# Stick-breaking attention: another order of the three exponential/logarithm steps across the chunk pipeline

## The chip, the cores and the metric

One Trainium2 chip; the program runs on 8 cores, each with its own two prompt sequences and one sample stream, no traffic between cores. The metric is the device time in microseconds of the slowest core, in the median of the runs. PE is the matrix engine (TensorE), ACT the ScalarE, DVE the VectorE, POOL the GpSimd, SP the SyncE.

## The reference

A one-layer encoder with an attention branch and a pooling branch. What the change touches is the attention, in which each score's weight is its sigmoid times the product of (1 - sigmoid) of all later keys:

```python
z = einsum('bqhd,bkhd->bhqk', q, k) * (SB_HEAD_DIM ** -0.5)
mask = kpos[None, :] < qpos[:, None]
log_beta = log_sigmoid(z)
log_1m = where(mask, log_beta - z, 0.0)
after = cumsum(log_1m, axis=3, reverse=True) - log_1m
a = where(mask, exp(log_beta + after), 0.0)
out = einsum('bhqk,bkhd->bqhd', a, v)
```

Prompt: 16 sequences of 2048 tokens, width 1024, 8 heads of 128. Sample: 8 streams of 64 new tokens after 4096 cached ones. Around it: RMSNorm and one input projection before, gates, two branch projections, the output projection and a last RMSNorm behind. All inputs and outputs are float32; the kernel multiplies in bfloat16.

## The kernel before

Each core runs, for each of its two sequences, stage 1 (norm, projection, attention, head by head) and stage 2 (pooling branch, merging, output projection). The second sequence's stage 1 also holds the sample stream. So there are 16 calls of `attention`, one for a head.

**Chunks.** A head is cut into blocks of 512 queries; for each, the key blocks of 128 are walked from the diagonal back to the first. One pair is a chunk: scores lie keys by queries in one PSUM bank. In the first four chunks of each block of queries, those on the diagonal, only 128, 256, 384 and 512 columns are left, and a mask is added; all later ones have 512 columns. A prompt head has 4 + 8 + 12 + 16 = 40 chunks, numbered 0 to 39 here. In the second sequence five more follow: the sample's own 64 columns (chunk 40) and four groups of eight cached key blocks, 8 x 64 columns each (chunks 41 to 44).

**What happens to chunk s.**
- QK(s) (line 399, and 403 for the mask): scores into bank ZB[s mod 3]. Three banks take turns.
- E(s) (line 414): ACT, exp of the scores, PSUM to a float32 buffer (two of these).
- SP(s) (line 416): ACT, ln(1 + E), that is softplus, to a bfloat16 buffer (three).
- B(s): PE adds two products to the same bank: negtri times SP(s) (line 429), the sum over keys inside the block, and negones times the running sum of the blocks before (line 437; not in the first chunk of a block of queries). DVE adds SP(s) to the running sum (line 450), into the other one of a pair of buffers.
- AT(s) (line 466): ACT, exp of the bank, PSUM to bfloat16 (three). It is the last reader of the bank.
- AV(s) (line 476): PE, value block times AT(s), summed in a bank of its own. After the last chunk of a block DVE multiplies by the gate (line 700).

**Extras.** Between the chunks lies the next head's projection, cut in items of 4 matmuls of 512 columns or 8 of 256, each followed by DVE copies out of PSUM (32 items a head; two more for the sample). After the 16th and the 32nd, 8 transposes of keys follow (line 570) that wait for a DVE copy. In the second sequence four items of 8 transposes of cached keys come first (line 625); their data comes by a DMA that POOL issues at the start of the head's code (line 616), behind the last items' POOL copy (line 606) of the head before. The last head of a sequence has no projection items. Items are spread evenly over all but the last three steps, so of 37 steps of a prompt head five have none (counting from 0: steps 7, 14, 22, 29 and 36).

**Order.** Every operation is appended to its engine's queue in the order of the Python calls, and each engine works its queue strictly in that order. `Prog.op` derives the waits: a reader waits for the last writer, a writer for the last writer and all readers since. So QK(s), which writes bank s mod 3, waits for AT(s-3), which read it. The loop over steps (lines 490 to 509) thus fixes the order on each engine. Before, ACT has E(s), SP(s), AT(s-1), and PE has B(s-1), QK(s+1), AV(s-2), then the extra. Between two heads ACT applies Silu to the next head's gate (line 634), with a table load before and after.

Of the kernel before, what the change touches and what calls it, by code (L numbers as in the profile page):

```python
# [130 lines left out]
def build_nc(NSEQ=2, T=2048, PAST=4096, DS=64, MTOK=1024, with_sample=True):  # L131
# [45 lines left out]
    ar = Arena(16512)  # L177
# [58 lines left out]
    psF = [nc.alloc_psum_tensor("psF%d" % i, [128, 512], F32) for i in range(7)]  # L236
# [9 lines left out]
    def nxt(name, n):  # L246
        v = rot.get(name, 0)
        rot[name] = v + 1
        return v % n

    def mm(out, lhsT, rhs, start, stop, reads, writes, skip=False):
        pg.op("pe", lambda e: e.matmul(out, lhsT=lhsT, rhs=rhs, start=start, stop=stop, skip_group_check=skip),  # L252
              reads=reads, writes=writes)
# [131 lines left out]
    def attention(chunks, gate_fn, extra=()):  # L385
        S = len(chunks)
        st = [dict() for _ in range(S)]
        pair_cur = [0]
        extra = list(extra)
        nextra = len(extra)  # L390
        done_extra = [0]

        def stageA1(i):
            c = chunks[i]
            z = ZB[nxt("ZB", 3)]
            st[i].update(z=z)
            K, n, a0, qn = c["K"], c["n"], c["a0"], c["qn"]
            for g, (kT_ap, kres, _, _) in enumerate(c["groups"]):
                mm(psF[z][0:K, a0 + g * qn:a0 + (g + 1) * qn], kT_ap, c["q"], g == 0, True,
                   reads=[kres] + c["qres"], writes=[("ps", z)], skip=g > 0)  # L400
            if c["diag"]:
                dn = c["dn"]
                mm(psF[z][0:K, a0:a0 + dn], ident_bf[0:K, 0:K], maskneg[0:K, 0:dn], False, True,
                   reads=["ident_bf", "maskneg"], writes=[("ps", z)], skip=True)

        def stageA2(i):
            c = chunks[i]
            z = st[i]["z"]
            er = nxt("E", 2)
            sr = nxt("SP", 3)  # L410
            st[i].update(sr=sr)
            K, n, a0, qn = c["K"], c["n"], c["a0"], c["qn"]
            zap = psF[z][0:K, a0:a0 + n]
            pg.op("act", lambda e: e.activation(out=Eb[er][0:K, a0:a0 + n], in_=zap, func=AF.Exp),  # L414
                  reads=[("ps", z)], writes=[("E", er)])
            pg.op("act", lambda e: e.activation(out=SPb[sr][0:K, a0:a0 + n], in_=Eb[er][0:K, a0:a0 + n], func=AF.Ln, bias=1.0),  # L416
                  reads=[("E", er)], writes=[("SP", sr)])

        def stageB(i):
            c = chunks[i]  # L420
            z, sr = st[i]["z"], st[i]["sr"]
            ar_ = nxt("AT", 3)
            st[i]["ar"] = ar_
            K, n, a0, qn = c["K"], c["n"], c["a0"], c["qn"]
            G = len(c["groups"])
            zap = psF[z][0:K, a0:a0 + n]
            cur = st[i]["pair"] * 2 + c["acc"]
            oth = st[i]["pair"] * 2 + 1 - c["acc"]
            mm(zap, negtri[0:K, 0:K], SPb[sr][0:K, a0:a0 + n], False, True, reads=["negtri", ("SP", sr)],
               writes=[("ps", z)], skip=True)  # L430
            if c["carry"]:
                if G == 1 and c["diag"]:
                    dn_ = c["dn"]
                    mm(psF[z][0:K, a0 + dn_:a0 + n], negones[:, 0:K], SPacc[cur][:, a0 + dn_:a0 + n], False, True,
                       reads=["negones", ("SPacc", cur)], writes=[("ps", z)], skip=True)
                elif G == 1:
                    mm(zap, negones[:, 0:K], SPacc[cur][:, a0:a0 + qn], False, True,
                       reads=["negones", ("SPacc", cur)], writes=[("ps", z)], skip=True)
                else:
                    mm(zap.rearrange("p (g q) -> p g q", g=G), negones[:, 0:K],  # L440
                       SPacc[cur][:, a0:a0 + qn].unsqueeze(1).to_broadcast([128, G, qn]), False, True,
                       reads=["negones", ("SPacc", cur)], writes=[("ps", z)], skip=True)
            for g2 in range(G - 1):
                ng = G - 1 - g2
                mm(psF[z][0:K, a0 + (g2 + 1) * qn:a0 + G * qn].rearrange("p (g q) -> p g q", g=ng), negones[:, 0:K],
                   SPb[sr][:, a0 + g2 * qn:a0 + (g2 + 1) * qn].unsqueeze(1).to_broadcast([128, ng, qn]), False, True,
                   reads=["negones", ("SP", sr)], writes=[("ps", z)], skip=True)
            if not c["last"]:
                if G == 1:
                    pg.op("dve", lambda e: e.tensor_tensor(out=SPacc[oth][0:K, a0:a0 + n], in0=SPacc[cur][0:K, a0:a0 + n],  # L450
                                                            in1=SPb[sr][0:K, a0:a0 + n], op=ALU.add),
                          reads=[("SPacc", cur), ("SP", sr)], writes=[("SPacc", oth)])
                else:
                    assert G in (2, 4, 8) and a0 == 0
                    t0_ = nxt("SPtmp", 2)
                    w = G * qn // 2
                    pg.op("dve", lambda e, w=w: e.tensor_tensor(out=SPtmp[t0_][:, 0:w], in0=SPb[sr][:, 0:w], in1=SPb[sr][:, w:2 * w], op=ALU.add),
                          reads=[("SP", sr)], writes=[("SPtmp", t0_)])
                    while w > qn:
                        w //= 2  # L460
                        pg.op("dve", lambda e, w=w: e.tensor_tensor(out=SPtmp[t0_][:, 0:w], in0=SPtmp[t0_][:, 0:w], in1=SPtmp[t0_][:, w:2 * w], op=ALU.add),
                              reads=[("SPtmp", t0_)], writes=[("SPtmp", t0_)])
                    pg.op("dve", lambda e: e.tensor_tensor(out=SPacc[oth][:, 0:qn], in0=SPacc[cur][:, 0:qn],
                                                           in1=SPtmp[t0_][:, 0:qn], op=ALU.add),
                          reads=[("SPacc", cur), ("SPtmp", t0_)], writes=[("SPacc", oth)])
            pg.op("act", lambda e: e.activation(out=ATb[ar_][0:K, a0:a0 + n], in_=zap, func=AF.Exp),  # L466
                  reads=[("ps", z)], writes=[("AT", ar_)])

        def stageC(i):
            c = chunks[i]  # L470
            ar_ = st[i]["ar"]
            K, n, a0, qn = c["K"], c["n"], c["a0"], c["qn"]
            o = c["obank"]
            for g, (_, _, v_ap, vres) in enumerate(c["groups"]):
                fst = c["first"] and g == 0
                mm(psF[o][:, a0:a0 + qn], v_ap, ATb[ar_][0:K, a0 + g * qn:a0 + (g + 1) * qn], fst, True,
                   reads=[vres, ("AT", ar_)], writes=[("ps", o)], skip=not fst)
            if c["last"]:
                gate_fn(c, o)

        def pre(i):
            c = chunks[i]
            if c["first"]:
                pair_cur[0] = nxt("SPpair", 2)
                for k in range(2):
                    kk = pair_cur[0] * 2 + k
                    pg.op("pool", lambda e, kk=kk: e.memset(SPacc[kk][:], 0.0), writes=[("SPacc", kk)])  # L487
            st[i]["pair"] = pair_cur[0]

        pre(0)  # L490
        stageA1(0)
        for step in range(S + 2):
            if step < S:
                stageA2(step)
            if 0 <= step - 1 < S:
                stageB(step - 1)
            if step + 1 < S:
                pre(step + 1)
                stageA1(step + 1)
            if 0 <= step - 2 < S:  # L500
                stageC(step - 2)
            if nextra:
                want = min(nextra, ((step + 1) * nextra + max(S - 3, 1) - 1) // max(S - 3, 1))
                while done_extra[0] < want:
                    extra[done_extra[0]]()
                    done_extra[0] += 1
        while done_extra[0] < nextra:
            extra[done_extra[0]]()
            done_extra[0] += 1
# [432 lines left out]
```

How the kernel before makes its waits and increments, by code:

```python
                def body(e):  # L101
                    waited = {}
                    for o in self.q[ename]:
                        need = {}
                        for d in o.deps:
                            k, v, _ = d.sig
                            if v > need.get(k, 0):
                                need[k] = v
                        for k, v in need.items():
                            if waited.get(k, 0) >= v:
                                continue
                            e.wait_ge(sems[k], v)
                            waited[k] = v
                        ins = o.fn(e)
                        if o.sig is not None:
                            ins.then_inc(sems[o.sig[0]], o.sig[2])
                    if ename == final_wait_eng:
                        for k, v in counts.items():
                            if waited.get(k, 0) < v:
                                e.wait_ge(sems[k], v)
```

## Time and profile before

| what | us |
|---|---|
| median of 2 runs (2507.36 to 2508.36) | 2507.86 |
| profiled execution | 2508.75 |
| its span on the slowest core (core 5) | 2506.9 |
| spans of the 8 cores | 2466.4 to 2506.9 |
| attention of the first sequence, slices of the page 3 to 11 | about 132 to 707 |
| PE busy / ACT busy / DVE busy over the span | 2031.5 / 1298.2 / 1091.5 |

A row of a timeline gives the start, the duration, the engine, the line, the operation with output and inputs, and in square brackets how long the engine idled ahead of it and who ended that. Matrix products are pipelined: one of 512 columns is listed with 0.38 us, but the next starts 0.216 us after it. A row with "x4" merges four instructions. Line 252 is the helper through which all matmuls go, so they are told apart by their tiles: psF<-qT,kT is QK, psF<-SP,negtri and psF<-SPacc,negones are B, psF<-AT,vtok is AV, psF<-hT,W and psF<-W,hT are items of the projection.

### The profile page before, as it was taken

The numbers are of one execution on the slowest core, as the hardware profiler recorded it, in microseconds if no ns is written. First come the engines' busy times: TensorE is split into PE (matmuls) and PEld (weight loads), VectorE is DVE, ScalarE is ACT, GpSimd is POOL, SyncE is SP. The second block draws the span as 40 slices with busy tenths as digits, with TensorE's granted clock in tenths as the row PEclk, the third lists the DMA queues.
The fourth block names the chain that finished last, engine by engine and source line by source line (L and its number), as shares of the span: only waits on it lengthen the run. The fifth ranks groups of instructions, "written<-read, shape, count | busy, mean of one in ns | idle before, by whom it ended". The sixth has DMA issues, their size and how long they took to land.

```text
span 2506.9 us, 40163 instructions; the slowest of 8 cores (2466.4 to 2506.9 us)
## 1 busy us (share of the span) xinstructions
PE 2031.5 (81%) x11848; PEld 1054.7 (42%) x11848; DVE 1091.5 (44%) x2411; ACT 1298.2 (52%) x2637; POOL 553.5 (22%) x731
## 2 busy tenths in 40 slices
PE   1698888898658897899267898889988779978896
PEld 1454444455223343344144555555554334433442
DVE  2454444454227125713444454445544363147324
ACT  2278888888831112112225888888888711121112
POOL 2021011110025331542002101110111154415430
PEclk9599999999989998999568999999999989989998
DMA  7251222320065686576626615552464185865573
GB/s 126 84 73 31 50 43 43 52 51 26 9 84 47 56 78 157 51 68 105 153 84 77 78 41 72 71 76 50 63 78 53 29 90 51 80 156 51 52 67 128
DMA packets 414810, 177.70 MB, mean 71 GB/s; under 512 B 337292, under 2 KB 400780, under 8 KB 414600
## 3 DMA queue, kind: packets, MB, share of 16 engines
q0 software_dynamic: 338560, 92.82, 37.9%
q1 hardware_dynamic: 76040, 82.32, 10.6%
q8 instruction: 103, 1.69, 0.3%
q14 instruction: 107, 0.88, 0.1%
HBM read 212.40 MB, written 51.30 MB: 105 GB/s over the span
## 4 chain that ended last, share of the span: by engine, by line
PE 65%; DMA 10%; DVE 9%; ACT 9%; issue 5%; POOL 1%; DVEq 0%; ACTq 0%; SPq 0%; POOLq 0%
PE psF L252 63%; DMA ktokc<-ck 3%; ACT SP L416 2%; DMA W<-w_in 2%; ACT AT L466 2%; DMA o<-xp 2%; ACT E L414 2%; DVE hn L348 2%; DVE S L770 2%; DMA W<-w_br_b 1%; DMA xt<-xp 1%; PE psT L625 1%; PE psT L353 1%; DVE o L857 1%; DVE GBT L733 1%
## 5 line engine op out<-in xcount | busy, mean ns | idle before, releaser
L252 PE MATMUL psF<-hT,W 128*128 128x512 bf16 (+1 forms) x3520 | 785.4, 372 | 104.0 <-DVE GBT L733 25.9
L252 PEld LDWEIGHTS psF<-hT,W 128*128 128x128 bf16 x3520 | 324.5, 101 | 484.8 <-issue 174.3
L416 ACT ACTIVATE SP<-E 128x512 bf16<-128x512 f32 (+4 forms) x680 | 385.1, 566 | 98.7 <-ACT E L414 2.1
L466 ACT ACTIVATE AT<-psF 128x512 bf16<-128x512 f32 (+4 forms) x680 | 353.1, 519 | 82.4 <-PE psF L252 77.8
L414 ACT ACTIVATE E<-psF 128x512 f32<-128x512 f32 (+4 forms) x680 | 357.8, 526 | 2.4
L252 PE MATMUL psF<-SP,negtri 128*128 128x512 bf16 (+4 forms) x680 | 240.1, 353 | 96.6 <-ACT SP L416 94.1
L252 PE MATMUL psF<-W,hT 128*128 128x256 bf16 (+1 forms) x2112 | 291.2, 285 | 0.4 <-DVE ktokb L565 0.2
L450 DVE TENSOR_TENSOR SPacc<-SPacc,SP 128x512 bf16<-128x512 bf16 (+3 forms) x584 | 217.0, 372 | 169.7 <-ACT SP L416 126.5
L252 PEld LDWEIGHTS psF<-W,hT 128*128 128x128 bf16 (+1 forms) x2112 | 213.8, 102 | 68.4 <-issue 3.5
L487 POOL MEMSET SPacc<- 128x512 bf16 x144 | 74.1, 531 | 748.8 <-PE psF L252 719.7
L252 PE MATMUL psF<-qT,kT 128*128 128x512 bf16 (+3 forms) x640 | 227.5, 358 | 1.3 <-ACT AT L466 1.1
L252 PE MATMUL psF<-AT,vtok 128*128 128x512 bf16 (+3 forms) x640 | 224.6, 351 | 4.6 <-ACT AT L466 4.6
L252 PE MATMUL psF<-SPacc,negones 128*128 128x512 bf16 (+3 forms) x608 | 212.2, 349 | 9.7 <-DVE SPacc L450 7.8
L816 ACT ACTIVATE sa<-psF 128x512 f32<-128x512 f32 (+1 forms) x72 | 40.0, 556 | 296.3 <-PE psF L252 291.2
L560 DVE COPY kvst<-psF 128x256 f32<-128x256 f32 x256 | 108.5, 424 | 173.0 <-PE psF L252 149.9
L820 DVE TENSOR_TENSOR sa<-psF,sa 128x512 f32<-128x512 f32 (+1 forms) x72 | 46.0, 639 | 304.5 <-PE psF L252 303.8
L760 ACT ACTIVATE sgb<-psF 128x512 bf16<-128x512 f32 (+1 forms) x72 | 39.7, 556 | 262.9 <-PE psF L252 221.8
L320 POOL DMA_DIRECT2D W<-w_in x192 | 170.6, 904 | 2.0 <-issue 1.0
L252 PEld LDWEIGHTS psF<-SP,negtri 128*128 128x128 bf16 (+1 forms) x680 | 67.3, 99 | 199.4 <-issue 173.1
L824 POOL TENSOR_TENSOR MT<-sa,sb 128x512 bf16<-128x512 f32 (+1 forms) x72 | 82.9, 1156 | 296.6 <-DVE sb L822 285.0
L252 PE MATMUL psF<-GAT,W 128*128 128x512 bf16 (+1 forms) x576 | 124.1, 358 | 0.0
L252 PE MATMUL psF<-GBT,W 128*128 128x512 bf16 (+1 forms) x576 | 124.1, 358 | 0.0
(118 smaller groups left out, 2137.6 us busy)
## 6 DMA issues: line engine op xcount, KB each, us to landing
W<-w_in POOLq DMA_DIRECT2D x192, 256.0 KB, 7.3
xt<-xp SPq DMA_DIRECT2D x32, 512.0 KB, 3.7
o<-xp SPq DMA_DIRECT2D x32, 512.0 KB, 4.5
y_p<-o SPq DMA_DIRECT2D x32, 512.0 KB, 3.0
k_p<-kvst SPq DMA_DIRECT2D x56, 256.0 KB, 2.4
v_p<-kvst SPq DMA_DIRECT2D x56, 256.0 KB, 2.9
W<-w_br_a POOLq DMA_DIRECT2D x32, 256.0 KB, 7.8
W<-w_br_b POOLq DMA_DIRECT2D x32, 256.0 KB, 8.9
```

What stands on the lines that cost most here:

```text
L252: pg.op("pe", lambda e: e.matmul(out, lhsT=lhsT, rhs=rhs, start=start, stop=stop, skip_group_check=skip), reads=reads, writes=writes)
L320: pg.op("pool", lambda e, s=s, j=j, src=src, c0=c0: e.dma_start(out=W[s][:, :, j, :], in_=src[:, :, c0:c0 + 128]), writes=[("W", s)], dma= ...
L348: pg.op("dve", lambda e: e.scalar_tensor_tensor(out=hn[hs][0:ntok, :], in0=xt[xs_][0:ntok, :], scalar=rsT[0:ntok, si:si + 1], in1=g_bc[0:n ...
L414: pg.op("act", lambda e: e.activation(out=Eb[er][0:K, a0:a0 + n], in_=zap, func=AF.Exp), reads=[("ps", z)], writes=[("E", er)])
L416: pg.op("act", lambda e: e.activation(out=SPb[sr][0:K, a0:a0 + n], in_=Eb[er][0:K, a0:a0 + n], func=AF.Ln, bias=1.0), reads=[("E", er)], w ...
L450: pg.op("dve", lambda e: e.tensor_tensor(out=SPacc[oth][0:K, a0:a0 + n], in0=SPacc[cur][0:K, a0:a0 + n], in1=SPb[sr][0:K, a0:a0 + n], op=A ...
L466: pg.op("act", lambda e: e.activation(out=ATb[ar_][0:K, a0:a0 + n], in_=zap, func=AF.Exp), reads=[("ps", z)], writes=[("AT", ar_)])
L487: pg.op("pool", lambda e, kk=kk: e.memset(SPacc[kk][:], 0.0), writes=[("SPacc", kk)])
L560: pg.op("dve", lambda e: e.tensor_copy(out=kvst[ks][:, :, tt % 4, :], in_=psF[b][:, 0:256].rearrange("p (j c) -> p j c", j=2)), reads=[("p ...
L770: pg.op(eng, lambda e, src=src, si_=si_, lo=lo, sh=sh, j=j, L=L: e.tensor_tensor(out=Sb[si_][:, j, lo:L], in0=src[:, j, lo:L], in1=src[:, ...
L820: pg.op("dve", lambda e, r=r, b=bb[2], n=n: e.tensor_tensor(out=sa[r][:, 0:n], in0=psF[b][:, 0:n], in1=sa[r][:, 0:n], op=ALU.mult), reads= ...
L824: pg.op("pool", lambda e, r=r, j=j, l0=l0, n=n: e.tensor_tensor(out=MT[:, j, l0:l0 + n], in0=sa[r][:, 0:n], in1=sb_[r][:, 0:n], op=ALU.add ...
```

## The change

The stage that held E and SP is split in two (`stageA2a`, `stageA2b`), so is the one that held B and AT (`stageB1`: the matmuls and the running sum; `stageB2`: AT). The loop calls them in another order and takes one step more: QK(s), SP(s-1), E(s), AT(s-2), AV(s-3), extras, B(s-1). On ACT the order is now SP(s-1), E(s), AT(s-2). No operation, buffer or bank is added or taken away.

```diff
-        def stageA2(i):
+        def stageA2a(i):
             c = chunks[i]
             z = st[i]["z"]
             er = nxt("E", 2)
-            sr = nxt("SP", 3)
-            st[i].update(sr=sr)
+            st[i].update(er=er)
             K, n, a0, qn = c["K"], c["n"], c["a0"], c["qn"]
             zap = psF[z][0:K, a0:a0 + n]
             pg.op("act", lambda e: e.activation(out=Eb[er][0:K, a0:a0 + n], in_=zap, func=AF.Exp),
                   reads=[("ps", z)], writes=[("E", er)])
+
+        def stageA2b(i):
+            c = chunks[i]
+            er = st[i]["er"]
+            sr = nxt("SP", 3)
+            st[i].update(sr=sr)
+            K, n, a0, qn = c["K"], c["n"], c["a0"], c["qn"]
             pg.op("act", lambda e: e.activation(out=SPb[sr][0:K, a0:a0 + n], in_=Eb[er][0:K, a0:a0 + n], func=AF.Ln, bias=1.0),
                   reads=[("E", er)], writes=[("SP", sr)])
 
-        def stageB(i):
+        def stageB1(i):
             c = chunks[i]
             z, sr = st[i]["z"], st[i]["sr"]
-            ar_ = nxt("AT", 3)
-            st[i]["ar"] = ar_
...
+
+        def stageB2(i):
+            c = chunks[i]
+            z = st[i]["z"]
+            ar_ = nxt("AT", 3)
+            st[i]["ar"] = ar_
+            K, n, a0 = c["K"], c["n"], c["a0"]
+            zap = psF[z][0:K, a0:a0 + n]
             pg.op("act", lambda e: e.activation(out=ATb[ar_][0:K, a0:a0 + n], in_=zap, func=AF.Exp),
                   reads=[("ps", z)], writes=[("AT", ar_)])
...
-        pre(0)
-        stageA1(0)
-        for step in range(S + 2):
+        for step in range(S + 3):
             if step < S:
-                stageA2(step)
+                pre(step)
+                stageA1(step)
             if 0 <= step - 1 < S:
-                stageB(step - 1)
-            if step + 1 < S:
-                pre(step + 1)
-                stageA1(step + 1)
+                stageA2b(step - 1)
+            if step < S:
+                stageA2a(step)
             if 0 <= step - 2 < S:
-                stageC(step - 2)
+                stageB2(step - 2)
+            if 0 <= step - 3 < S:
+                stageC(step - 3)
             if nextra:
                 want = min(nextra, ((step + 1) * nextra + max(S - 3, 1) - 1) // max(S - 3, 1))
                 while done_extra[0] < want:
                     extra[done_extra[0]]()
                     done_extra[0] += 1
+            if 0 <= step - 1 < S:
+                stageB1(step - 1)
```

## Rows read from the trace of the kernel before

**Rows 1.** The page, busy time of each engine and its share of the span.
```profile
PE 2031.5 (81%) x11848; PEld 1054.7 (42%) x11848; DVE 1091.5 (44%) x2411; ACT 1298.2 (52%) x2637; POOL 553.5 (22%) x731
```

**Rows 2.** Stretch of one head: length, busy PE, PEld, DVE, ACT, POOL, clock, DMA, GB/s.
```profile
277.00:349.00 72.00, 62.42 (x380) 34.82 (x380) 34.00 (x98) 62.60 (x128) 7.65 (x12) 0.98 0.26 45
```

**Rows 3.** Timeline of ACT, the last full steps of a head: start, us, instruction.
```profile
342.03 0.58 ACT L466 ACTIVATE AT<-psF 128x512 bf16<-128x512 f32 x1
342.50 0.59 ACT L414 ACTIVATE E<-psF 128x512 f32<-128x512 f32 x1
343.24 0.63 ACT L416 ACTIVATE SP<-E 128x512 bf16<-128x512 f32 x1
343.78 0.58 ACT L466 ACTIVATE AT<-psF 128x512 bf16<-128x512 f32 x1
344.25 0.59 ACT L414 ACTIVATE E<-psF 128x512 f32<-128x512 f32 x1
...
346.45 0.60 ACT L466 ACTIVATE AT<-psF 128x512 bf16<-128x512 f32 x1 [0.35 <-PE psF L252]
```

**Rows 4.** Groups of ACT instructions: count | busy us, mean ns | idle us before.
```profile
L416 ACT ACTIVATE SP<-E 128x512 bf16<-128x512 f32 (+4 forms) x680 | 385.1, 566 | 98.7 <-ACT E L414 2.1 <-DVE SPacc L450 1.3 <-DVE SPacc L463 0.4
L414 ACT ACTIVATE E<-psF 128x512 f32<-128x512 f32 (+4 forms) x680 | 357.8, 526 | 2.4
```

**Rows 5.** Timeline of PE, a full step with an extra.
```profile
293.34 0.38 PE L252 MATMUL psF<-SP,negtri 128*128 128x512 bf16 x1
...
294.21 1.03 PE L252 MATMUL psF<-hT,W 128*128 128x512 bf16 x4
295.07 0.38 PE L252 MATMUL psF<-SP,negtri 128*128 128x512 bf16 x1
```

**Rows 6.** Timeline of PE, late in the head of rows 3.
```profile
342.75 0.38 PE L252 MATMUL psF<-qT,kT 128*128 128x512 bf16 x1
...
345.98 0.38 PE L252 MATMUL psF<-SPacc,negones 128*128 128x512 bf16 x1
```

**Rows 7.** Timeline of ACT, E of chunks 0, 12 and 16 of one head.
```profile
279.87 0.28 ACT L414 ACTIVATE E<-psF 128x128 f32<-128x128 f32 x1
...
298.35 0.27 ACT L414 ACTIVATE E<-psF 128x128 f32<-128x128 f32 x1
...
303.81 0.59 ACT L414 ACTIVATE E<-psF 128x512 f32<-128x512 f32 x1
```

**Rows 8.** Timeline of PE, the transposes after the 32nd item.
```profile
338.14 0.55 PE L570 MATMUL psT<-ident_bf,ktokb 128*128 128x128 bf16 x7
...
339.57 0.38 PE L252 MATMUL psF<-SP,negtri 128*128 128x512 bf16 x1
```

**Rows 9.** Timeline of PE, the start of that head.
```profile
280.75 0.27 PE L252 MATMUL psF<-SP,negtri 128*128 128x128 bf16 x1 [4.03 <-ACT SP L416]
...
281.24 1.91 PE L252 MATMUL psF<-hT,W 128*128 128x512 bf16 x4
282.95 0.42 PE L252 MATMUL psF<-SP,negtri 128*128 128x256 bf16 x1
```

**Rows 10.** Timeline of ACT, second sequence: E(40), the next head's E(0) and E(40).
```profile
1410.24 0.21 ACT L414 ACTIVATE E<-psF 64x64 f32<-64x64 f32 x1
...
1426.31 0.28 ACT L414 ACTIVATE E<-psF 128x128 f32<-128x128 f32 x1
...
1493.89 0.21 ACT L414 ACTIVATE E<-psF 64x64 f32<-64x64 f32 x1
```

**Rows 11.** Timeline of PE, second sequence: the last item, transposes of cached keys, QK(5).
```profile
1412.22 1.06 PE L252 MATMUL psF<-W,hT 128*64 128x256 bf16 x8
...
1427.61 1.01 PE L625 MATMUL psT<-ident_bf,ktokc 128*128 128x128 bf16 x8 [5.44 <-DMA ktokc<-ck]
...
1429.56 1.01 PE L625 MATMUL psT<-ident_bf,ktokc 128*128 128x128 bf16 x8 [0.41 <-DVE SPacc L450]
...
1434.45 0.27 PE L252 MATMUL psF<-qT,kT 128*128 128x256 bf16 x1
```

## The prediction

> **What bounds the kernel now.** I read the page's shares first, then the stretches, the wait groups, and last the timelines of ACT and PE side by side through one head of attention. TensorE (PE) is busy 81% of the span, ScalarE (ACT) 52% [rows 1]. The average hides two kinds of stage. In one head of attention (277 to 349 us) ACT has 62.60 us of work in 72.00 us and PE 62.42 us [rows 2]: the attention stage has two nearly full engines, and the order between them decides. There are 16 such heads; 14 of them (all but the last of each sequence) carry the next head's projection as "extras". Stage 2 has none of the changed code.
>
> In a full step (512 columns) ACT runs E, SP, AT in turn. Starts in the timeline: AT 342.03, E 342.50, SP 343.24, AT 343.78, E 344.25 [rows 3]. So the pitches are AT to E 0.47, E to SP 0.74, SP to AT 0.54: 1.75 us a step. An instruction that needs nothing of the one ahead starts 0.09 to 0.11 us before that one's end; SP reads what E wrote and starts 0.15 us after its end. That gap is nearly all of the 98.7 us that ACT idles ahead of its 680 SP instructions (145 ns each) [rows 4]. PE, in a full step with an extra, does negtri, negones, QK, AV at 0.216 us each and the extra in 0.86: 293.34 to 295.07, 1.73 us [rows 5]. ACT's 1.75 therefore sets the pace, PE's 1.73 is 0.02 behind it. The reader should see in these rows that ACT can give back very little before PE is the bound.
>
> **The change, part by part.** No instruction is added or removed, on any engine.
>
> *PE, DVE, POOL order.* Written out over steps, PE's cycle before is B(s-1), QK(s+1), AV(s-2), extra. After it is QK(s), AV(s-3), extra, B(s-1): the same ring read from another starting point, so neighbours stay neighbours. Only the extras sit one place earlier in it. DVE and POOL follow it likewise. Cost in itself: 0.
>
> *ACT order.* Before: E(s), SP(s), AT(s-1). After: SP(s-1), E(s), AT(s-2). Between E(s) and SP(s) now lies AT(s-2), so the dependent gap is covered: pitches SP to E 0.54, E to AT 0.49 (0.59 less the 0.10 overlap; this pair is not in the trace, its nearest rows are AT to E 0.47 below and E's whole 0.59 above, with E to SP 0.74 as the far end), AT to SP 0.47. That is 1.50 us for ACT alone, 0.25 less a step [rows 3].
>
> *The wait that takes its place.* Scores lie in three PSUM banks (ZB). QK(s) reuses the bank of chunk s-3 and waits until AT(s-3) has read it. Before, E(s-1), SP(s-1) and AT(s-2) stood between AT(s-3) and E(s), a whole step of cover for QK(s). Now AT(s-3) is the very last thing ACT does before SP(s-1), E(s), and the ring closes within one step: AT(s-3) ends, QK(s) runs, E(s) may start, AT(s-2) follows it, QK(s+1) waits for that. Its price from rows: QK to a dependent ACT instruction 0.47 (negones at 345.98, AT at 346.45), E to AT 0.49, AT's own 0.58, AT's end to QK 0.14 (342.61 to 342.75) [rows 3, 6]. Sum 1.68, taken as 1.69. Behind the waiting QK stand AV, the extra and both B matmuls, all of PE. So a step now costs the larger of the ring and PE's work, with no running ahead: an easy step can't pay for a heavy one.
>
> Full step with extra: PE 1.73 against ring 1.69, takes 1.73; ACT's 1.75 before. Full step without extra: 1.69, before 1.75. The 0.25 us shrink to 0.02 and 0.06.
>
> The diagonal chunks (128, 256, 384, 512 columns) are worse. At 128 columns 0.054 us in each matmul (0.216/4), a mask matmul 0.054 more, E and AT shortened likewise (E of 128 columns 0.27 [rows 7]; for 256 columns the ring is 0.42 from QK over the mask to E, 0.28 for E, 0.72 for the full AT(s-2) and its wait), ring and PE work are, for the four in turn: 1.26 and 1.62; 1.42 and 1.29; 1.25 and 1.46; 1.54 and 1.46; the full step behind them 1.57 and 1.57. The larger ones add to 1.62 + 1.42 + 1.46 + 1.54 = 6.04, or 5.83 where an extra is skipped; before, such a group took 298.35 to 303.81 = 5.46 [rows 7], because PE and ACT could each work ahead.
>
> Sum for one head, steps 4 to 38, in us (an extra is skipped in steps 7, 14, 22, 29 and from 36 on):
> 12 full with extra x 1.73 = 20.76; step 9, 1.69; steps 8, 16, 28 x 1.57 = 4.71; 5 full without extra x 1.69 = 8.45; steps 17 and 35, with 8 transposes and their wait (338.14 to 339.57, 1.43 [rows 8]), 1.67 + 1.43 and 1.73 + 1.43 = 6.26; 128-column steps 1.46 + 1.62 + 1.62 = 4.70; 256-column 3 x 1.42 = 4.26; 384-column 1.46 + 1.25 + 1.46 = 4.17; 512 diagonal 3 x 1.54 = 4.62. Together 59.62.
>
> Start of a head: after the Silu and two table loads PE has idled 4.03 us and runs its next extra in 1.71 instead of 0.86 us, the lower of its two clock levels (1.2 GHz) by the durations [rows 9]. Followed instruction by instruction from E(0): QK(2) and the extra at the low clock last until 3.08 us, then B(1); QK(3) at 3.40, E(3) at 4.12, AT(1) ends at 4.98, QK(4) at 5.12. End: SP(39) now comes behind AT(37), so B(39) and AT(39) end 3.53 us after QK(39), 3.05 after E(39); before 2.80 (344.25 to 347.05 [rows 3]). New head, E(0) to the end of AT(39): 5.12 + 59.62 + 3.53 = 68.27. Before: 279.87 to 347.05 = 67.18 [rows 3, 7]. **Plus 1.1 us a head**, seven times in the first sequence.
>
> Heads of the second sequence have 45 chunks and 38 extras, the first four of them transposes of the cached keys. Their load is issued behind the last extra of the head before: 15.39 us from that extra's first matmul (1412.22) to the first transpose (1427.61) [rows 11]. Extras now come one place earlier, so the stall ends about 1.8 us sooner against the end of attention; the four transposes, 1.95 us apart, then bring QK(5) to 7.96 us after E(0), where it was 8.14 (1434.45 [rows 11]). Steps 5 to 39 sum to 60.56 by the same classes, so E(40) starts 0.45 later at 69.0; before, 67.6 (1426.31 to 1493.89 [rows 10]). From E(40) to the next head's E(0) I get 1.94 + 1.71 + 1.80 + 1.71 for QK(40) to QK(44), 4.33 to the last AT and 4.96 to E(0), less 0.45: 16.0, before 16.07 [rows 10]. Plus 1.3 a head, seven times. The last head of each sequence has no projection in it; there ACT's full steps win 0.05 each (22 of them), the ring in the diagonal steps and the slow start lose as much: 0.
>
> Sum: 7 x 1.1 + 7 x 1.3 = +17 us. On the profiled execution (2508.75 us, span 2506.9) that is 2526; it stands 0.9 above the median of the runs, so 2525.
>
> **Rivals.** *Faster, the gap is pure gain.* If QK(s) did not wait for AT(s-3), light steps would pay for heavy ones and a head would take the larger total. PE's steps 4 to 38 add to 53.2 us where the ring made it 59.6; ACT's add to less (58.7 before, less 35 x 0.25 and its waits). So 6.4 us less than forecast, 61.9 a head against 67.2, and in the two last heads 38 x 0.25 = 9.5: 14 x 5.3 + 2 x 9.5 = 93, 2415 us. For it speaks [rows 4], against it the code: three banks, and AT's read is named as a reader of the bank. It would decide from a fourth bank on. The Trainium skill, ScalarE: Activation LUTs, section "What ACT_TABLE_LOAD costs", gives 186 ns + 0.833 ns a column for an ACTIVATE with immediates and 93 ns of overlap back to back: 0.52 us each, 1.56 a step, an estimate by which ACT alone would free 0.19 a step; the rows give 0.25. Chance 0.06. The skill's Perfetto Trace Analysis, section "Optimization Strategy", speaks the other way: the same gap repeating on the engine that should be full can mean too little PSUM for the next tile. No row of before shows such a gap ahead of E (2.4 us in all over 680 [rows 4]); it would appear there now.
>
> *Slower: E to AT does not overlap.* If it costs E's whole 0.59, the ring is 1.79: 15 ring-bound steps by 0.10 and 12 full ones by 0.06 more, 2.2 us a head, 14 heads and some 3 in each of the others: 2525 + 37 = 2562. That is the point from which "slower by 2%" begins; at 0.74, the price of the E to SP pair, the ring is 1.94 and it is about 2630. AT to E overlaps by 0.11 though both read PSUM [rows 3], which speaks against it. Chance 0.13.
>
> *The start of a head gets better.* PE has one more extra to do ahead of the Silu gap, so its idle time is 3.2 instead of 4.0 us; if the clock then stays up, 1.1 us a head comes back: 2525 - 15 = 2510. The rows show a fallen clock after 4.03 and 5.44 us of idling [rows 9, 11]; none shows what 3 us do. Chance 0.15, within 2% too.
>
> **Numbers.** Forecast (ring) 0.66, start rival 0.15, no overlap 0.13, pure gain 0.06. Within 2% (about what a measurement of this kernel can tell from no change, 50 us) lie the first two: 0.81; slower 0.13, faster 0.06. The range: below, the start rival and pitches of 0.47 in place of 0.49 (0.3 us a head, 5 us), with some error of the step sums: 2500; above, E to AT at 0.59: 2560.
>
> **What the profile of the changed kernel would show.** ACT idle ahead of SP near 0 where it was 98.7 us, and idle ahead of E instead (about 0.1 to 0.2 us a step, released by PE) where it was 2.4. Full steps with extra at 1.73, without at 1.69, PE waiting for AT ahead of QK in the latter. Diagonal groups of 5.8 to 6.1 us. A head with E(0) to the last AT near 68.3 us. PE's sequence of neighbours unchanged. I am wrong if full steps without extras run at 1.5 (no ring), at 1.8 or more (no overlap), or if heads start at the full clock.

## The result and the profile after

| kernel | ratio to before | 95% interval |
|---|---|---|
| changed | 1.012 | 1.0077 to 1.0162 |

The change makes the kernel slower by 1.2%, about 30 us on 2508. Undisturbed executions of the changed kernel take 2531 to 2538 us (one took 2561); the profiled one was disturbed on cores 4 to 7 (their granted clock is 0.88 to 0.89 against 0.93 on the others), so every row of it below is from cores 0 to 3, whose spans are 2504.1 to 2534.6 us; before they were 2466.4 to 2505.8.

Groups of ACT instructions of the changed kernel, core 2 (count | busy us, mean ns | idle us before them and who ended it), to be read beside [rows 4]:

```profile
L422 ACT ACTIVATE SP<-E 128x512 bf16<-128x512 f32 (+4 forms) x680 | 385.1, 566 | 5.2 <-ACT AT L478 0.6
L413 ACT ACTIVATE E<-psF 128x512 f32<-128x512 f32 (+4 forms) x680 | 361.5, 532 | 205.8 <-PE psF L252 166.7
L478 ACT ACTIVATE AT<-psF 128x512 bf16<-128x512 f32 (+4 forms) x680 | 358.5, 527 | 11.7 <-PE psF L252 11.7
```

The dependent gap ahead of SP did go, 98.7 to 5.2 us. In its place ACT idles 205.8 us ahead of E, where it had next to nothing (2.4). The idle time ahead of SP, E and AT together was 98.2 + 2.2 + 75.6 = 176.0 us on core 2 before; now it is 222.7 there.

ACT of the changed kernel, core 3, full steps: the first with an item on PE, the second without.

```profile
466.02 0.60 ACT L413 ACTIVATE E<-psF 128x512 f32<-128x512 f32 x1
466.52 0.59 ACT L478 ACTIVATE AT<-psF 128x512 bf16<-128x512 f32 x1
466.99 0.63 ACT L422 ACTIVATE SP<-E 128x512 bf16<-128x512 f32 x1
467.75 0.60 ACT L413 ACTIVATE E<-psF 128x512 f32<-128x512 f32 x1
468.24 0.59 ACT L478 ACTIVATE AT<-psF 128x512 bf16<-128x512 f32 x1
...
469.45 0.60 ACT L413 ACTIVATE E<-psF 128x512 f32<-128x512 f32 x1
```

E to E is 1.73 with the item and 1.70 without, where [rows 3] have 1.75. E to AT, the pair that was not in the trace before, is 0.49. AT to SP is 0.47. SP to E is 0.76, though the two are independent: 0.54 would do (SP to AT in [rows 3]), and the other 0.22 is the wait for QK. PE, same core, same moment:

```profile
467.27 0.38 PE L252 MATMUL psF<-qT,kT 128*128 128x512 bf16 x1
...
468.28 0.38 PE L252 MATMUL psF<-SPacc,negones 128*128 128x512 bf16 x1
468.98 0.38 PE L252 MATMUL psF<-qT,kT 128*128 128x512 bf16 x1 [0.32 <-ACT AT L478]
```

PE had finished the step's B at 468.66 and stood until AT (468.24 + 0.59 = 468.83) had left the bank. QK started 0.15 us later, E 0.47 after QK. That is the ring, all four links in six rows: 0.47 + 0.49 + 0.59 + 0.15 = 1.70.

Where the 30 us came from, read from the first and last starts of E in each head:

| part | before, core 2 | changed, core 2 | changed less before |
|---|---|---|---|
| 7 heads with items, first sequence | 507.3 | 511.8 | 4.5 (cores 0 to 3: 1.9 to 5.6) |
| last head, first sequence, E(0) to last AT | 63.2 | 65.6 | 2.4 (cores 0 to 3: 0.8 to 2.4) |
| first head, second sequence, to the next E(0) | 92.3 | 96.8 | 4.5 |
| heads 2 to 7 of the second sequence | 490.4 | 505.9 | 15.5 |
| last head, second sequence | 72.2 | 74.7 | 2.5 |

Attention as a whole is 29.5 us longer on this core (1225.2 to 1254.7 us; 16.2 to 30.1 longer on cores 0 to 3). Its span grew by 18.0 only, because the stages between the two sequences' attention, which the change doesn't touch, took 601.4 us where they had taken 612.2; before, they lay between 599.5 and 623.0 on the eight cores.

The second sequence carries most of it. Starts of E(0) there, core 2, three before and four changed:

```profile
1493.28 0.28 ACT L414 ACTIVATE E<-psF 128x128 f32<-128x128 f32 x1
...
1574.88 0.28 ACT L414 ACTIVATE E<-psF 128x128 f32<-128x128 f32 x1
...
1656.65 0.28 ACT L414 ACTIVATE E<-psF 128x128 f32<-128x128 f32 x1
```

```profile
1582.14 0.28 ACT L413 ACTIVATE E<-psF 128x128 f32<-128x128 f32 x1
...
1665.87 0.28 ACT L413 ACTIVATE E<-psF 128x128 f32<-128x128 f32 x1
...
1749.75 0.28 ACT L413 ACTIVATE E<-psF 128x128 f32<-128x128 f32 x1
...
1834.53 0.28 ACT L413 ACTIVATE E<-psF 128x128 f32<-128x128 f32 x1
```

81.6 and 81.8 us a head before; 83.7, 83.9 and 84.8 now.

### The profile page after: what moved, and what is told of

It reads as the page before. It is cut to its first block, busy times and chain, and to the rows that moved or that the text cites. A ratio compares the mean times of both kernels' runs of the same rounds, so it can differ in the third digit from the quotient of the medians.

```text
span 2609.2 us, 39501 instructions; the slowest of 8 cores (2504.1 to 2609.2 us)
## 1 busy us (share of the span) xinstructions
PE 2152.1 (82%) x11848; PEld 1078.1 (41%) x11848; DVE 1089.7 (42%) x2411; ACT 1281.9 (49%) x2637; POOL 553.3 (21%) x731
## 3 DMA queue, kind: packets, MB, share of 16 engines
q8 instruction: 103, 1.69, 0.3%
## 4 chain that ended last, share of the span: by engine, by line
PE 68%; DMA 9%; ACT 9%; DVE 8%; issue 5%; POOL 1%; DVEq 0%; ACTq 0%; SPq 0%; POOLq 0%
PE psF L252 66%; DMA ktokc<-ck 3%; ACT E L413 3%; ACT AT L478 2%; DMA W<-w_in 2%; DVE hn L348 2%; DMA o<-xp 1%; DVE S L784 1%; PE psT L639 1%; DMA W<-w_br_b 1%; PE psT L353 1%; DMA xt<-xp 1%; DVE o L871 1%; DVE kvst L574 1%; DVE GBT L747 1%
## 5 line engine op out<-in xcount | busy, mean ns | idle before, releaser
L252 PE MATMUL psF<-hT,W 128*128 128x512 bf16 (+1 forms) x3520 | 823.1, 385 | 82.2 <-DVE GBT L747 23.9
L252 PEld LDWEIGHTS psF<-hT,W 128*128 128x128 bf16 x3520 | 332.9, 104 | 489.2 <-issue 274.2
L478 ACT ACTIVATE AT<-psF 128x512 bf16<-128x512 f32 (+4 forms) x680 | 358.0, 526 | 12.3 <-PE psF L252 12.3
L252 PE MATMUL psF<-W,hT 128*128 128x256 bf16 (+1 forms) x2112 | 303.8, 294 | 0.3
L252 PE MATMUL psF<-qT,kT 128*128 128x512 bf16 (+3 forms) x640 | 242.9, 380 | 57.7 <-ACT AT L478 55.1
L252 PE MATMUL psF<-SP,negtri 128*128 128x512 bf16 (+4 forms) x680 | 255.6, 376 | 27.6 <-ACT SP L422 25.2
L252 PEld LDWEIGHTS psF<-W,hT 128*128 128x128 bf16 (+1 forms) x2112 | 220.1, 105 | 75.0 <-issue 19.5
L252 PE MATMUL psF<-AT,vtok 128*128 128x512 bf16 (+3 forms) x640 | 239.2, 374 | 9.0 <-ACT AT L478 9.0
L252 PE MATMUL psF<-SPacc,negones 128*128 128x512 bf16 (+3 forms) x608 | 225.8, 371 | 16.1 <-DVE SPacc L454 14.0
L252 PEld LDWEIGHTS psF<-qT,kT 128*128 128x128 bf16 x640 | 65.6, 102 | 191.6 <-issue 182.3
L252 PE MATMUL psF<-GAT,W 128*128 128x512 bf16 (+1 forms) x576 | 130.3, 371 | 0.0
```

## The experiments

The theory: the loss is the ring QK, E, AT, QK, closed by the third score bank, because AT moved behind the next chunk's E. The rivals: the PE side of the new loop (items earlier, longer drain), the low clock, the output banks. Ratios are to the kernel before, run on the same chip.

### Only ACT's order undone

```diff
             if 0 <= step - 1 < S:
                 stageA2b(step - 1)
-            if step < S:
-                stageA2a(step)
             if 0 <= step - 2 < S:
                 stageB2(step - 2)
+            if step < S:
+                stageA2a(step)
```

> The changed loop with one thing undone: AT(s-2) is called ahead of E(s), so ACT has E(s), SP(s), AT(s-1) again as before the change, while PE, DVE and POOL keep the changed loop's order with the extras one place earlier. Ring theory (all of the loss is the place of AT in ACT's queue): the loss goes, ACT idles about 98 us ahead of SP again and next to nothing ahead of E, the last head of the first sequence takes 63.2 us again, E(12) to E(24) 20.7 to 20.8, and what stays is the gain at the start of a head (one more extra ahead of the Silu gap, 0 to 1.5 us a head): 0.990 to 1.000 of before. Rival (the loss comes from the PE side, extras earlier or the longer loop): 1.008 or more.

Measured: 1.003, interval 0.9984 to 1.0076, no difference from before can be told. Its ACT groups, core 2:

```profile
L422 ACT ACTIVATE SP<-E 128x512 bf16<-128x512 f32 (+4 forms) x680 | 384.2, 565 | 98.1 <-ACT E L413 2.6 <-DVE SPacc L454 0.9 <-DVE SPacc L467 0.4
L413 ACT ACTIVATE E<-psF 128x512 f32<-128x512 f32 (+4 forms) x680 | 357.3, 525 | 17.3 <-PE psF L252 14.6
```

The gap is back and the wait ahead of E is all but gone; the last head takes 63.2 us on all eight cores. All 16 heads together take 1222 to 1240 us on its cores; before it was 1225 to 1242, in the changed kernel 1252 to 1265 (cores 0 to 3). So the position of one call in ACT's queue carries the loss. The gain at the start of a head that was expected to remain doesn't show in the time: the first sequence's seven heads took 500.0 to 507.7 us (before 507.2 to 507.8), the second sequence gave nothing. The rival on PE's side falls as the main cause. Its own price is somewhere between -0.2 and +0.8%, and a trace of it shows: E(12) to E(24) takes 21.0 us in most heads of the first sequence, where 20.7 to 20.8 was expected.

### Four score banks, in both orders

```diff
-    ZB = [2, 3, 4]
-    OB = [5, 6]
+    ZB = [2, 3, 4, 5]
+    OB = [6]
-            z = ZB[nxt("ZB", 3)]
+            z = ZB[nxt("ZB", 4)]
-                ob_ = OB[nxt("OB", 2)]
+                ob_ = OB[nxt("OB", 1)]
```

(the last pair twice)

> The changed kernel with four score banks in place of three (the fourth taken from the two output banks, of which one is left). Ring theory: the changed order costs because QK(s) waits for AT(s-3), read within the same step; with four banks it waits for AT(s-4), a whole step earlier, so full steps with an extra go by PE's 1.73 us, those without by ACT's 1.50, light diagonal steps pay for heavy ones, ACT's idle time ahead of E falls from about 200 us to under 80, a prompt head (E(0) to last AT) from 67.4 or more to about 63, and the time to about 2440 us, 0.97 of before or less. Rival (the loss comes from something else in the new order: the longer drain, extras one place earlier, PE work itself): the head stays at 67 and the time at 2530 to 2545. Cost of the single output bank: at most 1 us a head for the wait on the gate.

Measured: 0.9959, 0.9939 to 0.9979. It beats both kernels, but the expectation was 0.97 or less, and ACT, expected under 80 us, still idles 181 us ahead of E:

```profile
L413 ACT ACTIVATE E<-psF 128x512 f32<-128x512 f32 (+4 forms) x680 | 365.8, 538 | 181.0 <-PE psF L252 151.9
```

The head without items tells why both are true. There PE has room, and the ring alone decides. ACT in that head, full steps:

```profile
682.38 0.61 ACT L413 ACTIVATE E<-psF 128x512 f32<-128x512 f32 x1
682.86 0.62 ACT L478 ACTIVATE AT<-psF 128x512 bf16<-128x512 f32 x1
683.33 0.66 ACT L422 ACTIVATE SP<-E 128x512 bf16<-128x512 f32 x1
683.85 0.63 ACT L413 ACTIVATE E<-psF 128x512 f32<-128x512 f32 x1
```

1.47 us a step, no wait at all: SP to E is 0.52 in place of 0.76. The whole head, by stretch (length, then busy us of PE, PEld, DVE, ACT, POOL, granted clock):

```profile
644.80:700.40 55.60, 42.98 (x167) 16.11 (x167) 15.51 (x39) 53.29 (x120) 2.10 (x4) 0.91 0.00 1
```

55.6 us, where three banks in the same order took 65.6 (63.7 to 65.6 in all, by the clock, see below) and the old order 63.2. This bears the ring out: one bank more, 8 to 10 us off a head of 65. In heads with items it gives little, about 1.2 us each, because the next limit stands right behind. So the gain over the old order lies in the two heads without items alone: they take 119.3 us together, against 135.5 before, and the other fourteen 1099.5 against 1095.9 (medians of the cores). PE of the same run, in a head with items:

```profile
305.63 0.27 PE L252 MATMUL psF<-SP,negtri 128*128 128x256 bf16 x1
306.65 0.22 PE L252 MATMUL psF<-SPacc,negones 128*128 128x128 bf16 x1 [0.74 <-DVE SPacc L454]
...
311.39 0.55 PE L584 MATMUL psT<-ident_bf,ktokb 128*128 128x128 bf16 x7
312.69 0.22 PE L584 MATMUL psT<-ident_bf,ktokb 128*128 128x128 bf16 x1 [0.75 <-DVE ktokb L579]
```

DVE of the same moment:

```profile
305.55 0.42 DVE L574 COPY kvst<-psF 128x256 f32<-128x256 f32 x1 [1.13 <-PE psF L252]
305.89 0.28 DVE L577 CAST vtok<-psF 128x128 bf16<-128x128 f32 x1
306.09 0.28 DVE L579 CAST ktokb<-psF 128x128 bf16<-128x128 f32 x1
306.29 0.21 DVE L454 TENSOR_TENSOR SPacc<-SPacc,SP 128x128 bf16<-128x128 bf16 x1
```

A step without an item, which should have let PE get ahead, loses 0.74 us to DVE: the running sum waits behind three copies of the item before it. The transposes lose 0.75. In the first sequence E(12) to E(24) takes 21.1 us with three and with four banks.

> The kernel before with four score banks and one output bank. Ring theory: the old order has a step of slack on the banks, so a fourth gives nothing; ACT's 1.75 us a full step stays; 2505 to 2525 us (the single output bank may cost up to 1 us a head). Rival (banks were already the limit before, or fewer output banks matter more than thought): below 2490 or above 2540.

Measured: 1.0025, 1.0007 to 1.0043. As expected, the old order has no use for the bank. The whole edit, the single output bank with it, is worth +0.25% there.

> The changed kernel with one output bank in place of two and the three score banks unchanged: the price of the bank that the four-bank runs give up. The first AV of a block waits for the gate product of the block before (DVE 0.69 us), four or five times a head, and in a ring that cannot catch up every wait should show: 0 to 1 us a head, 0 to 16 us on about 2535.

Measured: one execution, 2528.8 us, spans 2498.8 to 2527.2 by core; the changed kernel took 2531 or more. One execution is too little for a difference of a few us, but the trace has the price: E(12) to E(24) takes 21.23 us in most heads of the first sequence and 21.10 in the changed kernel. The output bank costs a tenth of a microsecond there, and nothing in it helps the rival.

### The low clock in the heads without items

```diff
+            if not nxt_items:
+                nxt_items = warm_items(hT)
             attention(chunks, gate, extra=pre + nxt_items)
```

`warm_items` gives 32 items of two matmuls of 512 columns from `ident_bf` and `hT` into a projection bank that nobody reads.

> The changed kernel with 32 dummy items (two matmuls of 512 columns each, result unused) in the last head of each sequence, which has no projection items. Those two heads took 65.6 and 74.7 us against 63.2 and 72.2 before. Clock theory: their loss is TensorE's low clock (1.2 GHz) in an engine with little to do, which lengthens QK inside the ring; with the dummies PE stays at 2.4 GHz and the first takes about 63.5 to 64 us though it does more work. Ring alone: the dummies change nothing or add, 65.6 or more. Elsewhere no change.

Measured: the last head of the first sequence took 64.1 to 64.5 us on the eight cores, a little above the 63.5 to 64 expected, and that of the second 72.8 to 73.7 (72.9 to 75.5 on cores 0 to 3 of the changed kernel). By stretch (columns as above), E(0) to E(12) and E(24) to the last AT of the first sequence's last head, the changed kernel and then the one with dummies, core 2 of each:

```profile
648.40:666.50 18.10, 13.60 (x47) 4.48 (x48) 4.05 (x11) 14.57 (x34) 1.57 (x3) 0.56 0.00 0
...
685.80:714.00 28.20, 19.48 (x68) 5.85 (x68) 6.58 (x16) 24.85 (x51) 0.00 (x0) 0.88 0.00 0
```

```profile
657.60:675.10 17.50, 14.31 (x67) 6.46 (x68) 4.05 (x11) 14.59 (x34) 1.54 (x3) 0.84 0.00 0
...
694.40:721.70 27.30, 21.17 (x91) 7.44 (x89) 6.57 (x16) 24.86 (x51) 0.00 (x0) 1.00 0.00 1
```

More work and less time: 17.5 in place of 18.1 us, 27.3 in place of 28.2, at a granted clock of 0.84 and 1.00 against 0.56 and 0.88, that is, less time at 1.2 and more at 2.4 GHz. It is no gain on every core: cores 1 and 3 of the changed kernel, whose clock had stayed higher by itself, took 64.0 and 64.1 us without dummies. The whole run (one execution, 2531.9 us) is too coarse for 1 or 2 us.

What the clock costs can be read from the runs without dummies, in the stretch E(4) to E(12) of that head. First the old order (before, core 2, and the run with ACT's order undone, core 4), then the changed order (the run with one output bank, core 0, and the changed kernel, cores 1 and 2):

```profile
648.66:660.93 12.27, 8.20 (x36) 3.27 (x36) 3.18 (x8) 11.01 (x26) 1.05 (x2) 0.88 0.00 1
651.90:664.18 12.28, 8.89 (x36) 3.52 (x36) 3.17 (x8) 11.02 (x25) 1.05 (x2) 0.79 0.00 1
```

```profile
654.61:666.90 12.29, 7.72 (x35) 2.90 (x35) 3.17 (x8) 10.81 (x24) 1.05 (x2) 0.95 0.00 1
661.37:674.08 12.71, 9.11 (x36) 3.02 (x35) 3.18 (x8) 10.82 (x25) 1.05 (x2) 0.80 0.00 1
653.13:666.50 13.37, 10.63 (x35) 3.29 (x35) 3.17 (x8) 10.81 (x24) 1.05 (x2) 0.58 0.00 1
```

The old order takes the same 12.3 us at a clock of 0.88 and of 0.79. The changed one takes 12.29 us at 0.95, 12.71 at 0.80 and 13.37 at 0.58. The whole head is 63.7 us long where the clock stayed up (the same core 0) and 65.6 where it fell, so the clock takes up to 1.9 us, differently on each core. What is left against 63.2, 0.5 us, is the new order itself: 0.3 of it in E(12) to E(24), 19.33 us against 19.0 at the full clock.

### The transposes as an item of their own

PE's wait for `ktokb` seemed worth removing in both orders: the eight transposes after the 16th and 32nd item become an item, taken a step later (heads 1 to 7).

```diff
-                    if tt % 8 == 7:
-                        g8 = tt // 8
-                        for q in range(8):
...
+                    if tt % 8 == 7 and h == 0:
+                        ktr(tt // 8)
...
+                if tt % 8 == 7 and h > 0:
+                    bytc[tt // 4].append(lambda g8=tt // 8: ktr(g8))
```

> Four score banks with the changed order, and the eight key transposes after the 16th and 32nd item made an item of their own (heads 1 to 7), so that PE does the next chunk's work while DVE makes the copy they wait for. If heads with extras are now bound by PE's queue (work plus its waits for DVE), the two stalls of 0.75 us a head go and two of the steps without an item take the 0.45 us of transposes: 1.5 us a head, 14 heads, about 21 us below the four-bank run's 2490: near 2470. If another limit stands right behind (DVE's running sum), 5 to 10 us.

> The kernel before with only the transposes made items of their own. Control for the two runs above: in the old order ACT is the bound (1.75 us a step) and the transpose steps cost ACT 0.55 to 1.15 us of waiting, twice a head. If PE has slack under ACT these waits go: up to 1.7 us a head, 5 to 24 us below before. If the four-bank runs owe their gain to the transposes alone, this kernel comes to the same time as they do.

> The changed order with three score banks and the transposes as items of their own. Ring theory: the two transpose steps lose their 1.43 us each and the transposes go into steps that the ring sets at 1.69 anyway, 2.4 us a head, 14 heads, 33 us below the changed kernel: 0.998 to 1.002 of before; so it stays 1.2 to 1.5% behind the old order with the same edit (0.986). Rival (after the transposes are apart the new order is as good as the old with three banks): 0.985 to 0.990.

> The old order with four score banks, one output bank and the transposes as items of their own: the last corner beside the runs of order, banks and transposes. Ring theory: ACT's 1.75 us a step bounds it, banks do nothing: 0.986 to 0.990, 0.6 to 1% behind the changed order with the same banks and items (0.980). Rival (the bank alone makes the gain): 0.980.

Measured, with the runs above, as ratios to before:

| | transposes inside the item | transposes apart |
|---|---|---|
| old order, 3 banks | 1 | 0.9861 (0.9825 to 0.9897) |
| old order, 4 banks | 1.0025 (1.0007 to 1.0043) | 0.9894 (0.9870 to 0.9917) |
| changed order, 3 banks | 1.012 (1.0077 to 1.0162) | 0.9979 (0.9955 to 1.0003) |
| changed order, 4 banks | 0.9959 (0.9939 to 0.9979) | 0.9798 (0.9776 to 0.9821) |

With three banks the changed order costs 1.2% in either column; with four it gains 0.7 and 1.0%. A fourth bank is worth nothing to the old order (+0.3% in either column) and 1.6 and 1.8% to the changed one. That is the ring theory's pattern in every cell, and no rival's. (The two cells in the upper right rest on two and four executions, the lower right on three.) Where the gain of the changed order with four banks lies can be read as before: the two heads without items take 119.1 us together, against 135.3 in the old order with the same banks and items, the other fourteen 1056 against 1062 (medians of the cores).

Two sizes were off. The transposes apart gave the old order 1.4%, 35 us, where I had put 24 at most. In the first sequence E(12) to E(24) fell from 20.7 to 19.4 us and E(24) to E(39) from 25.3 to 24.3 (core 2), 2.3 us a head for the two stalls, where I had put up to 1.7. And they gave the four-bank kernel about 40 us, twice what I had put: both stretches fell by 1.7 us in the first sequence, 3.4 us a head where 1.5 had been expected. What adds to the stalls' own 0.75 us was not traced. ACT's wait ahead of E in that kernel, core 2, 139.5 us against 181.0:

```profile
L413 ACT ACTIVATE E<-psF 128x512 f32<-128x512 f32 (+4 forms) x680 | 366.9, 540 | 139.5 <-PE psF L252 107.6 <-PE psT L568 0.4
```

A head of the first sequence with items takes 63.1 us from E(0) to its last AT on this core when the clock stays up, 67.3 or more in the changed kernel.

> As the run before, and the bfloat16 copy of the values is made by POOL from the float32 buffer instead of by DVE from PSUM (heads 1 to 7). DVE's three copies behind an item keep the running sum back (PE waits 0.6 to 0.75 us for it in a step without an item); one copy less is 0.2 us. Expected 0.2 to 0.4 us in each of some four steps a head, about 14 us less than the run before. Rival: POOL, whose queue also holds memsets, weight loads and the cache load, delays the values or the buffer and nothing or less is gained.

Its edit, on top of the four-bank kernel with transposes apart, is the engine of the copy into `vtok`:

```diff
-pg.op("dve", lambda e: e.tensor_copy(out=vtok[bf][:, tt, :], in_=psF[b][:, 128:256]),
+pg.op("pool", lambda e: e.tensor_copy(out=vtok[bf][:, tt, :], in_=kvst[ks][:, 1, tt % 4, :]),
```

It applies to heads 1 to 7; head 0 keeps the DVE copy.

Measured: 0.9787, 0.9755 to 0.9818, not to be told from 0.9798. Expected were 14 us. The trace shows some 5 us of them: the missing DVE copy moved E(12) to E(24) from 19.3 to 19.0 us in the first sequence, and all 16 heads together take 1170 us against 1175 (medians of the cores). Why it isn't more stays open.

## Why the prediction was right, and where its sum was not

**The direction, the class and the mechanism were right.** 1.2% slower, within the 2% forecast, about 2538 us against 2525, inside the range. Nearly the whole gain of 0.25 us a step went into a new wait, named ahead: ACT ahead of E. The size was not: +30 us where the sum had +17. On core 2 the parts are 4.5 (forecast 7.7) for the first sequence's seven heads, 20.0 (9.1) for those of the second, 4.9 (0) for the two last heads. The first came out smaller only because one error hid another, as told below; that part of the closeness is luck.

**The ring's price.** Forecast 1.69, measured 1.70; E to AT forecast 0.49, measured 0.49, so the "no overlap" rival falls (ring 1.79). Full step with an item 1.73, both.

**The diagonal groups.** Forecast 6.04, or 5.83 with a skipped item. E(12) to E(16), core 3, changed:

```profile
449.99 0.28 ACT L413 ACTIVATE E<-psF 128x128 f32<-128x128 f32 x1
...
451.66 0.38 ACT L413 ACTIVATE E<-psF 128x256 f32<-128x256 f32 x1 [0.71 <-PE psF L252]
...
456.14 0.60 ACT L413 ACTIVATE E<-psF 128x512 f32<-128x512 f32 x1
```

6.15 us, where [rows 7] have 5.46; in this group an item is skipped, so 5.83 is the figure to compare. The step from E(14), of 384 columns, to E(15) is the one without an item and was priced by the ring at 1.25; it took 1.50, because PE waited 0.62 us for the running sum:

```profile
454.00 0.22 PE L252 MATMUL psF<-SPacc,negones 128*128 128x128 bf16 x1 [0.62 <-DVE SPacc L454]
```

E(12) to E(24) is 21.1 us against the 20.85 of my classes. A term that compares only two resources leaves out the third.

**The start of a head.** Forecast: 3.2 us idle, clock uncertain. Two heads of the changed kernel, PE, core 2, to read beside [rows 9]:

```profile
209.60 0.22 PE L252 MATMUL psF<-SP,negtri 128*128 128x128 bf16 x1 [3.17 <-ACT SP L422]
...
209.87 1.45 PE L252 MATMUL psF<-hT,W 128*128 128x512 bf16 x4
...
283.33 0.22 PE L252 MATMUL psF<-SP,negtri 128*128 128x128 bf16 x1 [3.17 <-ACT SP L422]
...
283.61 1.03 PE L252 MATMUL psF<-hT,W 128*128 128x512 bf16 x4
```

3.17 us both times; the item then ran at 2.4 GHz in the second head, and fell to 1.2 GHz on its way in the first. E(0) to E(4) is 4.1 to 4.2 us in three of the seven heads on this core and 5.4 to 5.7 in the others; I had 5.6. Over the seven heads E(0) to E(4) takes 34.8 us, before 42.2. So the start rival, given 0.15 as if it were all or nothing, came true in part and gave 7.4 us back. From E(4) on the seven heads cost 11.9 us more, 1.7 each, where the sum had about 1.2: the steps from QK(4) to QK(39) take 60.2 us against the 59.62 of the sum. Both together make the 4.5.

**The second sequence: the step that was mis-sized.** Forecast +1.3 a head, measured +2.6 in heads 2 to 7 (15.5 over six on core 2) and +4.5 in the first. Mean of heads 2 to 7, core 2:

| stretch | before | changed | more | forecast |
|---|---|---|---|---|
| E(0) to QK(5) | 6.15 | 6.58 | +0.43 | -0.18 |
| QK(5) to E(40) | 59.48 | 61.37 | +1.89 | +1.60 |
| E(40) to the next E(0) | 16.10 | 16.36 | +0.26 | -0.07 |

Half of the error is in the first row. Its old value, 8.14 us, was read from one head, E(0) at 1426.31 in [rows 10], in which the first transposes stood until 1.30 us after E(0) for the cached keys, 5.44 us in all [rows 11]. In heads 2 to 7 of core 2 they start 1.3 to 1.9 us ahead of E(0), before the change already. The load does come sooner, as the prediction said (2.7 to 4.0 us ahead of E(0) in the changed kernel), but there is no delay left that this could shorten. Instead QK(5) comes late in three of the six heads (7.05 to 7.26 us after E(0), the other three 5.84 to 6.26): the item behind the transposes runs at the low clock there (1.70 to 1.91 us, in the others 1.02 to 1.38). One head of each kind, changed kernel, PE, core 2:

```profile
1502.20 1.91 PE L252 MATMUL psF<-hT,W 128*128 128x512 bf16 x4
...
1504.33 0.27 PE L252 MATMUL psF<-qT,kT 128*128 128x256 bf16 x1
```

```profile
1586.75 1.03 PE L252 MATMUL psF<-hT,W 128*128 128x512 bf16 x4
...
1587.99 0.27 PE L252 MATMUL psF<-qT,kT 128*128 128x256 bf16 x1
```

The other half is in the steps and the tail, 0.3 us each. In the first head, whose load is waited for by 11.0 us before and 11.2 after, nothing of the 1.8 us credited to it came.

**The last head of each sequence.** Forecast 0, measured 0.7 to 3.3 on cores 0 to 3. About 0.5 us in the first sequence is the new order at the full clock; the rest is the low clock, which I had counted only for the first steps. With QK inside the ring, the stretch E(4) to E(12) grows by 1.1 us when its clock goes from 0.95 to 0.58; the old order, with a step of cover, is as fast at 0.79 as at 0.93 (12.3 us); no run shows it lower. Which of PE's instructions in the ring carries the loss was not traced.

**The faster rival.** Its condition, a fourth bank, was tried. Where PE had room (the last heads) it gave the full 0.25 us a step and more. In heads with items it gave nothing against the old order: my 53.2 us of PE work left out PE's own waits for DVE, so "2415" was not to be had with the fourth bank alone; with the transposes apart as well it is 0.98 of before, about 2457.

Ahead of the result I had cited the Trainium skill (Perfetto Trace Analysis, "Optimization Strategy") for bubbles that come from too little PSUM. Before the change there were none ahead of E. This case's trace agrees after the change: there they are, 0.22 us a full step, and a fourth bank removes them in the heads where nothing else binds.

## What to carry to other kernels

Covering a dependent gap by a deeper software pipeline costs buffers: before moving an instruction behind its neighbour, walk the ring from the moment a buffer is released to the moment the next release becomes possible, in the order of each queue, and compare it with the step. Here 0.25 us a step was free in ACT's queue and the ring of three banks, 1.70 us against 1.75, took nearly all of it back, and with it the slack that let light steps pay for heavy ones. Count the clock too: at a granted clock of 0.80 the ring lost 0.4 us in a stretch of 12.3 that the old order, with its step of cover, took in the same time at 0.79. Price a part from several of its instances, not from the first one in the trace, and count for each resource also what it waits for.

## What the runs showed of the hardware that was not expected

After the same 3.17 us of idle PE time the engine went on at 2.4 GHz in one head (granted clock 1.00 from 283.3 to 288 us) and fell to 1.2 GHz in another (0.70 from 209.6 to 211.4 us, 0.55 up to 214). And with no wait between them the three ACT instructions of 512 columns take 1.47 us together: the next one starts 0.47 to 0.48 us behind E and AT, which read PSUM, and 0.52 us behind SP, which doesn't. Their listed durations are a little longer in that stretch (E 0.61 to 0.63 us in place of 0.60, SP 0.66 in place of 0.63), though the engine does more in the same time.
